# Gated linear attention in a two-block kernel: head norms' roots and reciprocals taken per token on 128x8 numbers and spread by diagonal products

## The chip, the cores and the metric

One core of one Trainium2 chip runs the whole program. The metric is the device time of one execution in microseconds (us); the kernel before has been run three times. TensorE is PE in the profile (its weight loads are PEld), VectorE is DVE, ScalarE is ACT, GpSimd is POOL and SyncE is SP. The profile is one execution taken by the hardware profiler, and Lnn in it is a line of the kernel.

## The reference, cut to what matters

The program computes two transformer blocks on 512 tokens of width 1024. The first block mixes tokens with gated linear attention (GLA, 4 heads of 128 values) and pooling, then has a mixture of 32 experts; the second has retention, a state space layer, differential attention and two feed-forward parts. The change touches one spot of the first block, the norm of each GLA head:

```python
def gla_output(o, g, w_norm):
    b_, _, n, _ = o.shape
    o = o.transpose(0, 2, 1, 3)
    o = o * lax.rsqrt(jnp.mean(o * o, axis=-1, keepdims=True) + EPS) * w_norm.astype(jnp.float32)
    gate = jax.nn.silu(g.astype(jnp.float32)).reshape(o.shape)
    return (o * gate).reshape(b_, n, GLA_WIDTH)
```

For every token and head, the 128 values of `o` are divided by the root of their mean square. So there are 512 x 4 roots and 512 x 4 reciprocals in the whole.

## The kernel before, in words

All five engines have a program of their own, written as functions that end in `_pe`, `_act`, `_dve`, `_pool` and `_sp`; they meet only by semaphores. Every engine executes its program in the order in which it is written, so an instruction that waits holds up all that stand behind it on its engine.

**Layout.** In the GLA stage an output tile has the 128 values of a head on the partitions and the 512 tokens along the row. The loop runs over `ht` (two pairs of heads) and within it over `d` (forward and backward); the four passes are `ci` = 0 to 3. The two heads of a pair (`hl` = 0, 1) gather their output `("o", ht, hl)` in two of the eight PSUM banks over both directions.

**A pass** (`gla_pe` L1565, `gla_act` L1667, `gla_dve` L1696) is: transposes of the decayed keys (`kut`); scores; on DVE the mask (L1711) and the decays of the next pass (`decay_dve`, two subtractions 128x768 and 128x512); on PE the products of the scores with the values; then the 11 chunk states in three groups of 4, 4 and 3 (`("u", ci, i)` products on PE, then one copy and `scalar_tensor_tensor`s 128x256 on DVE); then on DVE the products with the next pass's decays (`decay_products`), and on PE the products of the states with the queries, which wait for the last state.

**Side work.** Between the parts of a pass each engine calls `step()`, six times per pass at the same places on PE, ACT and DVE. A step advances one generator of the list `jobs` by one `yield`, and then one of the list `slow`. The norm of a pair of heads (`head_norm_pe` L1629, `head_norm_act` L1639, `head_norm_dve` L1653) is such a job: for the first pair it runs in the six steps of pass 2, here called A to F (before the transposes, before the scores, before the score-value products, after the first states, after the second states, before the state products). For the second pair there is no pass left, so `finish_all` (L1626, L1693, L1739) calls step after step until both lists are empty; these steps are called A' to G'. The `slow` list holds at that time the modulation products `ada_pe` (L885 to L915: two halves of four products with a 128x512 right side, then the four small products `adat`), with the copy between them on ACT (`ada_act`) and the addition after them on DVE (`add_ada` L933), and the state space layer's transposes (`s5_turn_pe`, products with KC as the left side in the profile).

**The norm before.** Step A: ACT squares both heads out of PSUM into `sqo`. Step B: PE multiplies by `ones` from the left, 128x512, so that every partition of a bank holds each token's sum (`sumsq_pe` L810); DVE makes mean plus EPS from it (`root1_dve` L818, 128x512); ACT takes the root in place (`root2_act` L823, 128x512). Steps D and E, one head in each: DVE takes the reciprocal (`root3_dve` L827, 128x512), multiplies the head's bank by it, gives the bank back, and multiplies by the norm's weight and the gate. PE takes the pair's banks off the list `inuse` in step D.

**Banks.** `bank()` (L257) hands out the eight PSUM banks in turn and skips those on `inuse`; `claim()` (L269) waits until those who read the bank's last content have given it back. A product can so be held up by a reader that has nothing to do with it.

**After the stage.** ACT's `out_act` (L1926) begins with a wait for DVE's and PE's notes `("all", "gla end")`. DVE's `out_dve` (L1940) begins with small operations on `SM` and `MOD` and then splits the mixed rows and the weights into high and low parts; PE's `out_pe` (L1956) begins with the modulation products 10 and 11 and then the output projection, which needs the low parts. POOL works through the set-up of the state space layer (`s5_pool`) beside all this, in tensor-by-tensor products from SBUF to SBUF. SP issues the weight loads in a fixed order (`fetch` L443); each waits until PE is done with the piece nine before it, so the loads of `w_out` and of modulation 11 wait for modulation 9 and 10.

Of the kernel before, what the change touches and what calls it, by code (L numbers as in the profile page):

```python
# [9 lines left out]
ALU = mybir.AluOpType  # L10
ACT = mybir.ActivationFunctionType
AX = mybir.AxisListType

EPS = 1e-6
# [324 lines left out]
def build(nc, ins, out):  # L339
# [10 lines left out]
    SM = sb("SM", [128, 256])  # L350
# [10 lines left out]
    PB = [PS[:, i * 512:(i + 1) * 512] for i in range(8)]  # L361
    hm_d = nc.dram_tensor("hm_scratch", (512, 1024), F32).ap()
    row_d = nc.dram_tensor("row_scratch", (2048, 1024), F32).ap()
    ident = KC[:, 0:128]
    ones = KC[:, 128:256]
# [20 lines left out]
    def pe(*key):  # L386
        return s_pe, at_pe[key]

    def dve(*key):
        return s_dve, at_dve[key]  # L390

    def act(*key):
        return s_act, at_act[key]
# [30 lines left out]
    def bank_of(name):  # L424
        return PB[banks[name]] if name in banks else PB[0]
# [376 lines left out]
    def sumsq_act(q, tag, src, nk, T, sq, there=None):  # L802
        for k in range(nk):
            if there is not None:
                q.wait_ge(*dve(*there, k))
            if k >= 2:
                q.wait_ge(*pe("sumsq", tag, k - 2))
            q.act(sq[k % 2][:, 0:T], src(k), ACT.Square, ("square", tag, k))

    def sumsq_pe(p, tag, nk, T, sq, mat=None, held=()):  # L810
        b = p.bank(("sumsq", tag), held)
        for k in range(nk):
            p.wait_ge(*act("square", tag, k))
            if k == 0:
                p.claim(("sumsq", tag))
            p.mm(PB[b][:, 0:T], ones if mat is None else mat, sq[k % 2][:, 0:T], k == 0, k == nk - 1, ("sumsq", tag, k))

    def root1_dve(v, tag, nk, T, r_, scale):  # L818
        v.wait_ge(*pe("sumsq", tag, nk - 1))
        v.ts(r_, bank_of(("sumsq", tag))[:, 0:T], scale, EPS, ALU.mult, ALU.add, ("var", tag))  # L820
        v.free(("sumsq", tag))

    def root2_act(q, tag, r_):  # L823
        q.wait_ge(*dve("var", tag))
        q.act(r_, r_, ACT.Sqrt, ("root", tag))

    def root3_dve(v, tag, r_):  # L827
        v.wait_ge(*act("root", tag))
        v.recip(r_, r_, ("rms", tag))
# [735 lines left out]
    def gla_pe(p):  # L1565
# [60 lines left out]
        p.finish_all()  # L1626
        p.note(("all", "gla end"))

    def head_norm_pe(p, ht, OB):  # L1629
        yield  # L1630
        for hl in range(2):
            sumsq_pe(p, ("head", ht, hl), 1, 512, [sqo[hl]])
        yield
        yield
        for b in OB:
            p.inuse.remove(b)
        yield

    def head_norm_act(q, ht):  # L1639
        for hl in range(2):  # L1640
            q.wait_ge(*pe("o", 2 * ht + 1, hl))
            q.wait_ge(*pe("poolw", 3))
            if ht:
                q.wait_ge(*pe("sumsq", ("head", 0, hl), 0))
            sumsq_act(q, ("head", ht, hl), lambda k: bank_of(("o", ht, hl))[:, :], 1, 512, [sqo[hl]])
        yield
        for hl in range(2):
            root2_act(q, ("head", ht, hl), ro[hl])
        yield
        yield  # L1650
        yield

    def head_norm_dve(v, ht):  # L1653
        yield
        for hl in range(2):
            root1_dve(v, ("head", ht, hl), 1, 512, ro[hl], 1.0 / 128)
        yield
        yield
        for hl in range(2):
            h4 = 2 * ht + hl  # L1660
            root3_dve(v, ("head", ht, hl), ro[hl])
            v.tt(ro[hl], bank_of(("o", ht, hl))[:, :], ro[hl], ALU.mult)
            v.free(("o", ht, hl))
            v.stt(GX[:, h4, :], ro[hl], C("glan"), GX[:, h4, :], ALU.mult, ALU.mult)
            yield
# [359 lines left out]
    o = 8500  # L2025
# [2495 lines left out]
```

## Time and profile before

| what | value |
|---|---|
| three runs, median (lowest to highest) | 2923.93 us (2920.68 to 2927.28) |
| the profiled execution, its own time | 2925.58 us |
| its span, first to last instruction | 2923.8 us |
| PE busy in the span | 2769.2 us (95%) |
| DVE busy | 1581.8 us (54%) |
| ACT busy | 1141.1 us (39%) |
| POOL busy | 248.9 us (9%) |
| mean granted clock of PE | 0.972 of full speed |

The GLA stage runs from about 188 us to 316 us, and the output projection begins at about 325 us. A share of busy time over the whole span says little of this stage; it is read from the order of time there. In a row of the order of time, the first number is the start in us from the span's start, the second the length of the group in us, then engine, line, operation, output<-input, shapes and count, and in brackets how long the engine stood idle before it and who released it. PE records two matmuls for one f32 product, so x8 is four products. PEclk is the clock that PE was granted, as a share of 2.4 GHz: 0.50 is 1.2 GHz.

### The profile page before, as it was taken

The page shows a single profiled execution, that of the slowest core. Times are in us where ns is not written, and L with a number is a line of the kernel's source. Part 1 is how long each engine was busy: PE and PEld are TensorE (multiplying, and loading weights), DVE is VectorE, ACT ScalarE, POOL GpSimd, SP SyncE. Part 2 cuts the span into 40 slices and gives each one's busy share as a digit, 9 for nine tenths or more (in the row PEclk, how much of TensorE's full clock was granted, in tenths as well). Part 3 has the DMA queues.
Part 4 walks back from the last instruction along what each step waited for, and adds up shares of the span by engine and source line. Part 5 has one row for each costly group of instructions (what it writes and reads, how often), then busy time and mean ns, then how long its engine had stood idle before and what let it go on. Part 6 is the DMA issues. An engine that isn't in the chain of part 4 may idle for free.

```text
span 2923.8 us, 33774 instructions
## 1 busy us (share of the span) xinstructions
PE 2769.2 (95%) x13072; PEld 1993.4 (68%) x13072; DVE 1581.8 (54%) x1981; ACT 1141.1 (39%) x1442; POOL 248.9 (9%) x241
## 2 busy tenths in 40 slices
PE   7987899999999999999989989999999999999998
PEld 4855575556655555556577758888887767888887
DVE  6557653556655545556453665443466566434446
ACT  4242313445554444445423234323344265322324
POOL 1064730000100000000000000000000000000000
PEclk9998989999999999999989989999999999999999
DMA  7244839999999999999863215332322211333210
GB/s 246 71 140 137 286 118 394 407 411 415 415 416 416 415 370 357 414 416 419 349 229 99 80 34 175 88 107 91 104 87 90 83 30 47 93 91 104 91 58 29
DMA packets 163226, 615.96 MB, mean 211 GB/s; under 512 B 15349, under 2 KB 33667, under 8 KB 112532
## 3 DMA queue, kind: packets, MB, share of 16 engines
q1 hardware_dynamic: 149232, 571.39, 52.0%
q0 software_dynamic: 9872, 30.84, 3.1%
q10 hardware_dynamic: 3956, 11.52, 1.1%
q8 instruction: 104, 1.70, 0.2%
q14 instruction: 62, 0.51, 0.1%
HBM read 596.88 MB, written 25.43 MB: 213 GB/s over the span
## 4 chain that ended last, share of the span: by engine, by line
PE 43%; DVE 4%; ACT 1%; DMA 1%; issue 1%; DVEq 0%; SPq 0%; ACTq 0%
PE ps L274 42%; DVE arena L194 1%; DMA arena<-row_scratch 1%; DVE arena L217 1%; PE ps L292 1%; DVE arena_r L205 0%; DVE arena L205 0%; DVE ring_r L480 0%; ACT arena L239 0%; DVE arena L213 0%; ACT wunits L470 0%; PE ps L286 0%; DVE arena L199 0%; DVE H L194 0%; DVE arena L201 0%
## 5 line engine op out<-in xcount | busy, mean ns | idle before, releaser
L274 PE MATMUL ps<-arena_r,wunits 128*128 128x512 f32 (+1 forms) x3520 | 1097.5, 393 | 10.9 <-DVE arena_r L194 5.7
L480 DVE TENSOR_TENSOR ring_r<-ring,wunits 128x1024 fp32r<-128x1024 f32 (+1 forms) x513 | 614.4, 1219 | 631.7 <-ACT wunits L470 619.7
L470 ACT ACTIVATE wunits<-ring 128x1024 fp32r<-128x1024 f32 (+1 forms) x513 | 529.6, 1049 | 716.5 <-PE ps L274 684.8
L274 PEld LDWEIGHTS ps<-arena_r,wunits 128*128 128x128 f32 x3520 | 661.7, 190 | 157.3 <-issue 12.0
L274 PE MATMUL ps<-arena_r,ring_r 128*128 128x512 f32 (+1 forms) x1760 | 687.2, 390 | 0.0
L274 PE MATMUL ps<-wunits,arena_r 128*128 128x512 f32 x1792 | 511.4, 398 | 3.7 <-ACT wunits L470 3.7
L274 PEld LDWEIGHTS ps<-wunits,arena_r 128*128 128x128 f32 x1792 | 333.7, 188 | 89.6 <-ACT wunits L470 11.1
L274 PEld LDWEIGHTS ps<-arena_r,ring_r 128*128 128x128 f32 x1760 | 333.2, 189 | 69.5
L274 PE MATMUL ps<-ring,arena 128*64 128x512 f32 (+2 forms) x1408 | 352.7, 587 | 14.5 <-issue 5.7
L274 PE MATMUL ps<-arena 128*64 128x512 f32 (+10 forms) x1436 | 250.5, 423 | 30.0 <-ACT arena L239 8.4
L274 PEld LDWEIGHTS ps<-ring,arena 128*64 128x64 f32 (+1 forms) x1408 | 118.5, 144 | 201.9 <-issue 180.6
L274 PE MATMUL ps<-ring_r,arena_r 128*128 128x512 f32 x716 | 238.8, 395 | 18.1 <-DVE ring_r L480 17.5
L274 PEld LDWEIGHTS ps<-arena 64*128 64x128 f32 (+4 forms) x1436 | 135.1, 182 | 112.9 <-issue 63.5
L239 ACT ACTIVATE arena<-ps 128x512 f32<-128x512 f32 (+5 forms) x211 | 127.4, 604 | 194.3 <-PE ps L274 111.1
L194 DVE TENSOR_TENSOR arena_r<-ps,arena_r 128x1024 fp32r<-128x1024 f32 (+1 forms) x34 | 39.5, 1162 | 287.4 <-ACT arena_r L239 287.0
L274 PEld LDWEIGHTS ps<-ring_r,arena_r 128*128 128x128 f32 x716 | 132.9, 188 | 57.8 <-DVE ring_r L480 29.2
L292 PEld LDWEIGHTS ps<-KC,arena 128*128 128x128 f32 (+3 forms) x730 | 84.9, 165 | 60.7 <-issue 47.4
L480 DVE TENSOR_TENSOR arena_r<-arena,wunits 128x1024 fp32r<-128x1024 f32 x90 | 108.7, 1223 | 30.1 <-ACT wunits L470 29.8
L194 POOL TENSOR_TENSOR ring<-ring 128x512 f32<-128x512 f32 (+5 forms) x90 | 108.3, 1203 | 174.1 <-DVE ring L194 124.3
L239 ACT ACTIVATE arena<-ps,arena 128x512 f32<-128x512 f32 (+4 forms) x97 | 63.3, 653 | 151.9 <-PE ps L274 134.9
L292 PE MATMUL ps<-KC,arena 128*128 128x128 f32 (+3 forms) x730 | 103.8, 281 | 19.3 <-DMA arena<-in_x 12.3
L239 ACT ACTIVATE arena<-arena 128x512 f32<-128x512 f32 (+5 forms) x108 | 63.8, 591 | 130.5 <-DVE arena L194 89.5
(191 smaller groups left out, 1895.4 us busy)
## 6 DMA issues: line engine op xcount, KB each, us to landing
ring<-in_w_gu SPq DMA_DIRECT2D x163, 1024.0 KB, 16.8
ring<-in_w_down SPq DMA_DIRECT2D x125, 1024.0 KB, 16.4
arena<-in_w_gu SPq DMA_DIRECT2D x93, 1024.0 KB, 16.2
ring<-in_w_ada SPq DMA_DIRECT2D x48, 512.0 KB, 5.5
ring<-in_ffn_w_gate SPq DMA_DIRECT2D x44, 512.0 KB, 3.7
ring<-in_ffn_w_up SPq DMA_DIRECT2D x44, 512.0 KB, 3.7
ring<-in_ffn_w_down SPq DMA_DIRECT2D x40, 512.0 KB, 3.6
ring<-in_diff_w_qkv SPq DMA_DIRECT2D x24, 512.0 KB, 3.7
```

Of the source, the lines that this page charges most:

```text
L194: self.inc(self.e.tensor_tensor(o, x, y, op), key)
L217: self.inc(self.e.tensor_reduce(o, x, AX.X, op), key)
L239: self.inc(self.e.activation(o, x, f, **kw), key)
L274: ins = self.e.matmul(o, l_, r_, start=start, stop=stop, skip_group_check=True)
L292: ins = self.e.transpose(o, x, self.ident[0:k, 0:k])
L470: q.inc(q.e.activation(h, raw, ACT.Copy), (st.tag, "hi", i))
L480: q.inc(q.e.tensor_tensor(lo, raw, h.bitcast(F32), ALU.subtract), (st.tag, "lo", i))
```

## The change

`head_norm_pe` now has the sums come out with the tokens on the partitions: for each head four products with a 128x128 tile of squares on the left and two columns of `ones` on the right, all in one bank `("hs", ht)`. DVE makes mean plus EPS from every second of the 16 columns, 128x8 into `hroot` (columns 244 to 251 of `SM`), ACT takes the root of these 128x8, DVE the reciprocal of the 128x8, and then DVE multiplies the identity by one column at a time, 128x128, eight times, into `ro`: diagonal matrices. PE multiplies them by `ones` from the left, eight products 128x128 into two banks `("hr", ht, hl)`, which spreads each token's number over all partitions again. ACT copies these banks to `ro`, and DVE's last two operations per head are as before. In steps: squares A, sums B, mean and root B, reciprocal and diagonals C, spread and copies D, last operations E and F; PE takes the pair's banks off `inuse` in F, two steps later than before.

```diff
+    hroot = SM[:, 244:252]
+
     def head_norm_pe(p, ht, OB):
         yield
+        b = p.bank(("hs", ht))
         for hl in range(2):
-            sumsq_pe(p, ("head", ht, hl), 1, 512, [sqo[hl]])
+            p.wait_ge(*act("head square", ht, hl))
+            if hl == 0:
+                p.claim(("hs", ht))
+            for m in range(4):
+                at = 8 * hl + 2 * m
+                p.mm(PB[b][:, at:at + 2], sqo[hl][:, m * 128:(m + 1) * 128], ones[:, 0:2], at == 0, at == 14,
+                     ("hs", ht) if at == 14 else None)
+        yield
+        yield
+        for hl in range(2):
+            b = p.bank(("hr", ht, hl))
+            p.wait_ge(*dve("hdiag", ht, hl))
+            p.claim(("hr", ht, hl))
+            for m in range(4):
+                ms = slice(m * 128, (m + 1) * 128)
+                p.mm(PB[b][:, ms], ones, ro[hl][:, ms], m == 0, m == 3, ("hr", ht, hl) if m == 3 else None)
         yield
         yield
         for b in OB:
...
             q.wait_ge(*pe("o", 2 * ht + 1, hl))
             q.wait_ge(*pe("poolw", 3))
             if ht:
-                q.wait_ge(*pe("sumsq", ("head", 0, hl), 0))
-            sumsq_act(q, ("head", ht, hl), lambda k: bank_of(("o", ht, hl))[:, :], 1, 512, [sqo[hl]])
+                q.wait_ge(*pe("hs", 0))
+            q.act(sqo[hl], bank_of(("o", ht, hl))[:, :], ACT.Square, ("head square", ht, hl))
+        yield
+        q.wait_ge(*dve("hvar", ht))
+        q.act(hroot, hroot, ACT.Sqrt, ("hroot", ht))
+        yield
         yield
         for hl in range(2):
-            root2_act(q, ("head", ht, hl), ro[hl])
-        yield
-        yield
+            q.wait_ge(*pe("hr", ht, hl))
+            q.copy(ro[hl], bank_of(("hr", ht, hl))[:, :], ("hrms", ht, hl))
+            q.free(("hr", ht, hl))
         yield
 
     def head_norm_dve(v, ht):
         yield
+        v.wait_ge(*pe("hs", ht))
+        v.ts(hroot, bank_of(("hs", ht))[:, 0:16:2], 1.0 / 128, EPS, ALU.mult, ALU.add, ("hvar", ht))
+        v.free(("hs", ht))
+        yield
+        v.wait_ge(*act("hroot", ht))
+        v.recip(hroot, hroot)
         for hl in range(2):
-            root1_dve(v, ("head", ht, hl), 1, 512, ro[hl], 1.0 / 128)
+            for m in range(4):
+                v.ts(ro[hl][:, m * 128:(m + 1) * 128], ident, hroot[:, 4 * hl + m:4 * hl + m + 1], None, ALU.mult, None,
+                     ("hdiag", ht, hl))
         yield
         yield
         for hl in range(2):
             h4 = 2 * ht + hl
-            root3_dve(v, ("head", ht, hl), ro[hl])
+            v.wait_ge(*act("hrms", ht, hl))
             v.tt(ro[hl], bank_of(("o", ht, hl))[:, :], ro[hl], ALU.mult)
             v.free(("o", ht, hl))
             v.stt(GX[:, h4, :], ro[hl], C("glan"), GX[:, h4, :], ALU.mult, ALU.mult)
```

## Rows read from the trace of the kernel before

**Rows 1.** Stretches: busy us (count) of PE, PEld, DVE, ACT, POOL; PEclk, DMA share, GB/s

```profile
274.00:278.00 4.00, 0.00 (x0) 0.00 (x0) 3.97 (x2) 0.00 (x0) 0.00 (x0) 0.50 0.00 0
```

**Rows 2.** Order of time, PE, pass 2

```profile
256.38 1.02 PE L274 MATMUL ps<-BPT,KC 128*128 128x512 f32 x2
257.33 1.07 PE L274 MATMUL ps<-ring,CW 128*32 128x512 f32 x8
...
270.96 0.70 PE L274 MATMUL ps<-arena 64*128 64x256 f32 x2 [2.51 <-DVE arena L194]
278.06 1.23 PE L274 MATMUL ps<-arena 64*128 64x256 f32 x4 [6.40 <-DVE BPT L194]
...
281.01 3.68 PE L274 MATMUL ps<-arena 64*128 64x64 f32 x32
```

**Rows 3.** Order of time, DVE, pass 2

```profile
261.40 3.25 DVE L194 TENSOR_TENSOR arena<-arena 128x768 f32<-128x768 f32 x2
...
266.83 3.35 DVE L213 RECIPROCAL arena<-arena 128x512 f32<-128x512 f32 x1
...
279.36 1.51 DVE L205 SCALAR_TENSOR_TENSOR arena<-arena,ps 128x256 f32<-128x256 f32 x3 [0.57 <-PE ps L274]
280.98 1.75 DVE L194 TENSOR_TENSOR arena<-arena 128x768 f32<-128x768 f32 x2
```

**Rows 4.** Order of time, DVE and ACT, the second pair's norm

```profile
302.00 0.60 ACT L239 ACTIVATE BPT<-ps 128x512 f32<-128x512 f32 x1
...
304.92 3.35 DVE L213 RECIPROCAL arena<-arena 128x512 f32<-128x512 f32 x1
308.31 0.69 DVE L194 TENSOR_TENSOR arena<-ps,arena 128x512 f32<-128x512 f32 x1
...
314.47 0.88 DVE L205 SCALAR_TENSOR_TENSOR arena<-BPT,COLS,arena 128x512 f32<-128x512 f32 x1
```

**Rows 5.** Order of time, PE, from the second pair's norm to the output projection

```profile
301.21 1.05 PE L274 MATMUL ps<-SM,arena 128*128 128x2 f32 x8
...
314.58 3.47 PE L274 MATMUL ps<-ring,CW 128*32 128x512 f32 x16 [3.19 <-DVE BPT L194]
...
321.62 3.83 PE L274 MATMUL ps<-ring,CW 128*32 128x512 f32 x12 [0.27 <-DMA ring<-in_w_ada]
...
327.51 0.73 PE L274 MATMUL ps<-arena_r,wunits 128*128 128x512 f32 x2 [1.16 <-DVE arena_r L194]
```

**Rows 6.** Operations by line and form: count | busy us, mean ns of one | idle before

```profile
L199 DVE TENSOR_SCALAR arena<-KC,SM 128x128 f32<-128x128 f32 x28 | 8.0, 287 | 1.0
L201 DVE TENSOR_SCALAR SM<-ps 128x8 f32<-128x8 f32 x7 | 1.2, 166 | 4.4 <-PE ps L274 3.9
```

**Rows 7.** Order of time, DVE, a root of 128x8 numbers in the router

```profile
392.93 0.20 DVE L213 RECIPROCAL SM<-SM 128x8 f32<-128x8 f32 x1 [0.28 <-ACT SM L239]
```

**Rows 8.** Order of time, DVE, small operations beside POOL after the GLA stage

```profile
315.66 1.47 DVE L199 TENSOR_SCALAR SM<-MOD 128x8 f32<-128x8 f32 x1
...
317.37 1.76 DVE L209 CAST SM<-MOD 128x8 fp32r<-128x8 f32 x1
319.16 0.17 DVE L209 CAST SM<-MOD 128x8 fp32r<-128x8 f32 x1
```

**Rows 9.** Order of time, POOL, tensor products beside both norms

```profile
261.31 1.06 POOL L194 TENSOR_TENSOR ring<-ring 128x512 f32<-128x512 f32 x1
...
268.14 1.26 POOL L194 TENSOR_TENSOR ring<-ring 128x512 f32<-128x512 f32 x1
...
304.97 0.68 POOL L194 TENSOR_TENSOR ring<-ring 128x256 f32<-128x256 f32 x1
...
317.18 1.91 POOL L194 TENSOR_TENSOR ring<-ring 128x1024 f32<-128x1024 f32 x1
...
326.99 2.72 POOL L194 TENSOR_TENSOR ring<-ring 128x1024 f32<-128x1024 f32 x1
```

**Rows 10.** Order of time, SP, loads that wait for modulation 9

```profile
308.76 1.66 SPq L457 DMA_DIRECT2D ring<-in_w_out  x3
```

## The prediction

> **What bounds the kernel now.** I read the stretches first, then the order of time engine by engine around the two norms. 95% busy PE says little here: in the GLA stage PE waits for DVE. In pass 2 it stands idle 2.51 and 6.40 us until DVE gives back the two output banks of the first pair [rows 2]; from 274 to 278 us it does nothing and its clock is at 0.50, the lower of its two levels [rows 1], so that what follows runs at half rate (the 32 records at 281.01 take 3.68 us). DVE meanwhile has no gap but 0.57 us [rows 3]: masks, decays, states, and two reciprocals of 3.35 us. Its third group of states ends at 279.36 + 1.51 = 280.87, and PE's state products start at 281.01 [rows 2, 3]. So what sets the end of pass 2 is DVE's string of work, with PE's answers in it. For the second pair nothing is left to hide the norm: squares, sums, roots, two reciprocals and two pairs of products follow each other from 301.2 to 315.6 [rows 4, 5, 8], DVE again the engine that works throughout. Behind it DVE's small operations and splits release PE's output projection at 327.51 [rows 5].
>
> The third thing to see is POOL. It runs tensor products from 261.31 to 269.4 beside the first norm (six of them left) and from 304.97 to 326.99 + 2.72 = 329.7 beside the second (three of 128x256, six of 128x512, six of 128x1024) [rows 9]. A DVE reciprocal beside them takes 3.35 us as elsewhere [rows 3, 4]. But a 128x8 `tensor_scalar` at 315.66 takes 1.47 us and a 128x8 cast 1.76, where the next cast takes 0.17 [rows 8]: the cast began 0.19 us after a POOL product of 1.91 us did, and ended with it (319.13 against 319.09) [rows 8, 9]. Two decay subtractions take 3.25 us beside POOL and 1.75 without [rows 3]. DVE operations that read only SBUF, in one or two tensors, are thus held until POOL's running product ends; the reciprocal, of all of them, is not.
>
> **The change part by part.** 0.2% of this time is 5.8 us, about what a measurement can tell from none; that is the bar for "faster" and "slower" below.
>
> *Sums and small numbers.* On PE eight small products replace two of 128x512. Four of the new shape take 1.05 us [rows 5], so 2.1; those removed took 1.02 each [rows 2]: nothing. On DVE mean and EPS fall from two operations (0.69 each by the product of that size [rows 4]) to one of 0.17 [rows 6], and root and reciprocal become a trip of 0.28 and 0.20 [rows 7]. That removes 2 x 3.35 of reciprocal per pair and about 1.2 us of DVE; with ACT's roots gone too, about 8 us of serial work per pair.
>
> *Diagonals.* Added are eight `tensor_scalar` 128x128 from SBUF with a column as factor: 0.287 us each where POOL rests [rows 6], 2.5 us with gaps. Beside POOL no row shows this form. Lower bound: free, 2.5 us. Upper bound: each waits out one product, that is for the first pair six turns of 1.06 + 0.1 and two free ones, for the second three turns of 0.7 and five of 1.16. I take the upper, by the nearest row, the 128x8 `tensor_scalar` of 1.47. Between them lies two per turn, as the casts did it [rows 8]; but POOL has its next product ready at once, and where a cast of 0.17 that ended 0.04 us after POOL's product could be followed by a second, a diagonal of 0.287 ends later and more likely leaves the turn to POOL.
>
> The Trainium skill ("SBUF — State Buffer", section "Who interferes with whom") states that `tensor_scalar`, `copy` and `cast` from SBUF can take VectorE's second port, that this port is locked for a whole instruction, and that whichever engine issues first blocks the other. By that rule it is one diagonal per product and the sum below stands; by the row of the two casts it is two, and the sum ends 4 us lower (third rival).
>
> *First pair, pass 2.* The masks end at about 262 (the scores' bank is now that of modulation 5, whose copy ends some 0.7 us later than the scores could start). Diagonals end at 262 + 6 x 1.16 = 269.0. Decays, now without POOL, 1.75, four state operations of 0.5: 273.0. Here the later return tells. With four banks on the list, PE's next modulation half falls on the bank of the first states, and the second group's products on the banks of the first group and of the spread, so both start only now: 1.07 us [rows 2] and about 1.1, or 1.7 (half of the 3.47 at 314.58 [rows 5]) and 2.2 at the lower clock. Second states 2.0, one head's last two operations 0.69 + 0.75 to 0.88 [rows 4], third states 1.55: the end is 280.3 to 282.2, against 280.87. The two bank waits of 8.9 us are gone, but they had covered nothing that DVE does not still need. I take +0.5. The spread's eight products (2 us) and ACT's two copies (0.60 each [rows 4]) lie beside DVE's decays; without that cover they would cost 3 us.
>
> *Second pair.* Sums end at 304.2, diagonals start at 305.0 and end at 305.0 + 3 x 0.7 + 5 x 1.16 = 312.9. Two things are queued behind them. On PE, the spread of the second head stands ahead of modulation 8's small products and all of modulation 9. On DVE, the last two operations of both heads stand behind the addition that needs those small products. So: spread 314.0, small products 1.05, addition 315.3 at the earliest, about 316 with the hand-overs; then 0.69 + 0.88 per head, each second one (two SBUF inputs) held by a 128x1024 product: end at 321, against 315.6. Not all of that is lost. DVE's next eight operations took from 315.66 to 327.4 because each was held by one of POOL's six big products; POOL has now done four of these. Its last ends at about 327, then come 1.2 + 0.8 + 0.7 uncovered, and the second low part is there at 329.8: +2.3. On SP, the three loads at 308.76 [rows 10] wait for modulation 9 and so move to about 315.7, with the loads of modulation 11 behind them; PE ends modulation 11 at about 328 (before 321.62 + 3.83 = 325.45), just inside. POOL's own queue only loses 0.1 us a turn. I take +2.3, bounds +2 and +4.
>
> *Sum.* +0.5 + 2.3 = +2.8 us. PE is nearly gapless from 327.5 to the experts, so nothing swallows it. On the profiled execution's 2925.58 that makes 2928.4; the median of the runs shown lies 1.65 lower, 2926.7 on it. I say 2927. The forecast's own range is +1 to +5: 2925 to 2929.
>
> **The rivals.**
>
> *No hold on the diagonals: faster.* If this form passes beside POOL as the reciprocal does, diagonals end at 264.6 and 307.5, the first stage gains 4 us (its decays then meet POOL and take 3.25), the second 2: 6 us, 2918 on the median. For it: no row shows the form beside POOL. Against: the 1.47. Should in addition the two bank waits of 8.9 us count in full, it would be up to 9; DVE's single gap of 0.57 speaks against that.
>
> *The wait for the diagonals slows PE: slower.* In the tail PE does 1 us of work in the 7 us up to 312.9. After 3.19 us of idling at 314.58 it ran 16 records in 3.47 us, not 2.1 [rows 2, 5]. At the lower clock the second spread costs +1, small products +0.9, modulation 9 +1.3, its small products +0.9, modulation 10 +1.3: PE then ends modulation 11 at 331.5 to 333 and becomes the last to arrive, +4 to +6 in the tail, and +1.3 in pass 2: +6 to +7, 2930.5 on the median. It decides once the half clock lasts into modulation 9, since the slack on PE is only 1.8 us (328 against 329.8). For it: the clock row of the same kind of wait [rows 1]. Against: in the tail the waits are broken by the first spread.
>
> *Two diagonals per turn.* They end at 267 and 309.6; -2 in the first stage, +0.5 in the second: -1.5, 2922.5. For it the second cast of 0.17, against it the longer operation.
>
> *The change does not do what it says.* The later return could leave PE as late as before, on other banks. By the order in which banks are handed out it partly does; that is in the forecast.
>
> **How the numbers follow.** Forecast 0.45, all "same" but 0.04 slower; two per turn 0.15, same; no hold 0.14, faster; bank waits in full 0.03, faster; slow PE 0.23, slower. That is faster 0.17, same 0.56, slower 0.27. The range takes in the no-hold case at its 2918 and the slow PE up to 2932.
>
> **What would show it.** Right, if DVE's 128x128 `tensor_scalar` beside POOL take about 1.1 us from 262 to 269 and 0.7 to 1.1 from 305 to 313, PE's waits of 2.51 and 6.40 are replaced by waits for the diagonals and the states, the third states end near 281, and DVE stands idle near 313 to 316 until the addition. If these operations take 0.29 us, the first rival has it. If the row of modulation 9 shows half rate near 316, the second. The prediction is wrong if the output projection starts over 4 us away from 330, or if time moves outside 255 to 332 us.

## The result, and the profile after

The changed kernel takes 2935.89 us (median of 20 runs, 2926.27 to 2945.21), the kernel before 2925.24 (20 runs beside it, 2920.68 to 2931.45): 1.003 of it, with an interval of 1.002 to 1.0041. That is slower by 10.7 us, and above the 2932 at which the forecast's range ends.

The profiled execution is one of the shortest of the changed kernel (2927.02 us, span 2924.9; the kernel before 2925.58). So its span tells little of the loss, and its GLA stage has to be read. First DVE, pass 2 and then the tail (the stretch of the second pair, up to the output projection) in order of time, against [rows 3, 4]:

```profile
262.20 4.37 DVE L199 TENSOR_SCALAR arena<-KC,SM 128x128 f32<-128x128 f32 x4
266.61 3.33 DVE L199 TENSOR_SCALAR BPT<-KC,SM 128x128 f32<-128x128 f32 x4
...
277.65 2.03 DVE L205 SCALAR_TENSOR_TENSOR arena<-arena,ps 128x256 f32<-128x256 f32 x4 [3.65 <-PE ps L274]
...
281.37 1.51 DVE L205 SCALAR_TENSOR_TENSOR arena<-arena,ps 128x256 f32<-128x256 f32 x3
...
306.86 2.45 DVE L199 TENSOR_SCALAR arena<-KC,SM 128x128 f32<-128x128 f32 x4
309.35 4.71 DVE L199 TENSOR_SCALAR BPT<-KC,SM 128x128 f32<-128x128 f32 x4
317.73 0.17 DVE L936 TENSOR_TENSOR MOD<-ps,COLS 128x8 f32<-128x8 f32 x1 [3.67 <-PE ps L274]
...
321.82 1.93 DVE L205 SCALAR_TENSOR_TENSOR arena<-BPT,COLS,arena 128x512 f32<-128x512 f32 x1
...
331.35 1.49 DVE L194 TENSOR_TENSOR arena_r<-arena,arena_r 128x512 fp32r<-128x512 f32 x2
```

The diagonals last from 262.20 to 269.94 and from 306.86 to 314.06, about 1 us each. That is the hold: while POOL's products run, a diagonal that has to wait ends 0.08 to 0.09 us behind one of them, so one passes per product. The last of the second pair beside its neighbour, DVE's row and POOL's:

```profile
312.92 1.14 DVE L199 TENSOR_SCALAR BPT<-KC,SM 128x128 f32<-128x128 f32 x1
312.88 1.10 POOL L194 TENSOR_TENSOR ring<-ring 128x512 f32<-128x512 f32 x1
```

DVE then stands 3.65 us in pass 2 for state products, whose third states end at 282.88, and 3.67 us in the tail for the addition. The reciprocals of [rows 3, 4] are gone, and the norm ends at 323.75, where it ended at 315.35 [rows 4]. The first two low parts are there at 332.84 (331.35 + 1.49); in the kernel before it was 327.45.

The same tail on PE, against [rows 5]:

```profile
306.08 3.45 PE L274 MATMUL ps<-ring,CW 128*32 128x512 f32 x16
309.46 1.28 PE L274 MATMUL ps<-arena,KC 128*128 128x128 f32 x8
314.12 2.08 PE L274 MATMUL ps<-BPT,KC 128*128 128x128 f32 x8 [3.38 <-DVE BPT L199]
315.99 1.71 PE L274 MATMUL ps<-SM,arena 128*128 128x2 f32 x8
317.62 3.64 PE L274 MATMUL ps<-ring,CW 128*32 128x512 f32 x16
322.00 1.87 PE L274 MATMUL ps<-SM,arena 128*128 128x2 f32 x8 [0.74 <-ACT arena L239]
323.80 3.39 PE L274 MATMUL ps<-ring,CW 128*32 128x512 f32 x16
329.04 1.05 PE L274 MATMUL ps<-ring,CW 128*32 128x512 f32 x4 [1.84 <-DMA ring<-in_w_ada]
...
333.90 1.05 PE L274 MATMUL ps<-ring,CW 128*32 128x512 f32 x4 [0.29 <-DMA ring<-in_w_ada]
334.88 0.73 PE L274 MATMUL ps<-arena_r,wunits 128*128 128x512 f32 x2
```

Behind the wait for the second head's diagonals stand modulation 8's small products (315.99), modulation 9 (317.62), its small products (322.00) and modulation 10 (323.80), all at half rate: the windows of that stretch give PE's clock (third number from the end) as 0.50, its lower level.

```profile
315.00:320.00 5.00, 5.00 (x26) 3.19 (x29) 2.13 (x3) 0.60 (x1) 4.76 (x4) 0.50 0.10 36
320.00:325.00 5.00, 4.26 (x24) 2.18 (x20) 4.67 (x5) 1.44 (x2) 4.84 (x3) 0.50 0.77 262
```

SP's queue shows what that leads to, against [rows 10]:

```profile
309.94 11.71 SPq L457 DMA_DIRECT2D ring<-in_w_out  x4
321.70 5.90 SPq L457 DMA_DIRECT2D ring<-in_w_ada  x4
```

The four `w_out` loads take 11.71 us because they wait for modulation 9, and behind them the first load of modulation 11 goes out at 321.70, 0.44 us after modulation 9 ended. The other three wait for parts of modulation 10. The last, the first row below, goes out as modulation 10 ends (323.80 + 3.39 = 327.19); the second row is the same load in the kernel before, where modulation 10 waits for the norm [rows 5] and ends at 318.05:

```profile
327.23 0.37 SPq L457 DMA_DIRECT2D ring<-in_w_ada  x1
318.07 0.37 SPq L457 DMA_DIRECT2D ring<-in_w_ada  x1
```

PE is through with modulation 11 at 334.95 and starts the output projection, 9.5 us later than in the kernel before (325.38). There PE then waited 1.16 us for the second low part [rows 5], so the projection's second group of products comes 8.2 us later (335.68 against 327.51). DVE had the low parts at 332.84: PE and the loads were last, DVE not far ahead.

### The profile page after: what moved, and what is told of

It is laid out like the page before. It is cut to its first block, busy times and chain, and to the rows that moved or that the text cites. A ratio compares the mean times of both kernels' runs of the same rounds, so it can differ in the third digit from the quotient of the medians.

```text
span 2924.9 us, 33900 instructions
## 1 busy us (share of the span) xinstructions
PE 2774.9 (95%) x13128; PEld 1998.5 (68%) x13128; DVE 1577.3 (54%) x1993; ACT 1141.3 (39%) x1444; POOL 247.1 (8%) x241
## 4 chain that ended last, share of the span: by engine, by line
PE 44%; DVE 4%; ACT 1%; DMA 1%; issue 1%; DVEq 0%; SPq 0%; ACTq 0%
PE ps L274 43%; DVE arena L194 1%; DMA arena<-row_scratch 1%; PE ps L292 1%; ACT arena L239 1%; DVE arena_r L205 0%; DVE ring_r L480 0%; DVE arena L217 0%; ACT wunits L470 0%; PE ps L286 0%; DVE arena L213 0%; DVE arena L199 0%; DVE arena L205 0%; DVE H L194 0%; ACT arena_r L239 0%
## 5 line engine op out<-in xcount | busy, mean ns | idle before, releaser
L274 PE MATMUL ps<-arena_r,wunits 128*128 128x512 f32 (+1 forms) x3520 | 1096.6, 393 | 10.1 <-DVE arena_r L194 4.5
## 6 DMA issues: line engine op xcount, KB each, us to landing
ring<-in_w_gu SPq DMA_DIRECT2D x163, 1024.0 KB, 16.6
```

The source lines that it names most:

```text
L274: ins = self.e.matmul(o, l_, r_, start=start, stop=stop, skip_group_check=True)
```

## The experiments

Every run is set against runs of the kernel before on the same chip. The second column has the difference of the medians in us and the ratio with its 95% interval; an interval that takes in 1 shows no difference. Modulation 9's end, the first load of modulation 11 behind it and the first product of the output projection are us in each run's one profiled execution, whose own time is the last column.

| run | to the kernel before [interval] | mod. 9 ends | first load | output projection | execution |
|---|---|---|---|---|---|
| before | | 309.59 | 310.46 | 325.38 | 2925.58 |
| h2_before_again | | 311.57 | 312.64 | 327.71 | 2927.43 |
| after | +10.7, 1.003 [1.002, 1.0041] | 321.26 | 321.70 | 334.88 | 2927.02 |
| e1_again | +11.4, 1.0033 [1.0019, 1.0048] | 326.28 | 326.72 | 345.92 | 2942.18 |
| e2_act_diag | -2.6, 0.9993 [0.9982, 1.0004] | 311.42 | 312.04 | 326.98 | 2921.98 |
| e3_first_only | +6.1, 1.0025 [1.0016, 1.0035] | 321.65 | 322.09 | 335.61 | 2934.97 |
| e4_second_only | +15.1, 1.0047 [1.0035, 1.0059] | 324.99 | 325.43 | 343.57 | 2942.39 |
| f1_wide_sums | +5.6, 1.0023 [1.0008, 1.0037] | 321.74 | 322.18 | 337.49 | 2931.84 |
| f2_fill | +10.0, 1.0037 [1.0024, 1.0049] | 320.97 | 321.59 | 333.99 | 2931.00 |
| f3_late3 | +1.0, 1.0004 [0.999, 1.0018] | 313.39 | 314.16 | 331.65 | 2926.42 |
| f5_e3_turn | +3.2, 1.0013 [1.0001, 1.0025] | 311.38 | 311.99 | 327.52 | 2930.95 |
| f6_before_turn | +4.0, 1.0012 [1.0002, 1.0021] | 320.57 | 321.00 | 334.26 | 2931.48 |
| g1_pool_waits | -1.4, 0.9994 [0.9982, 1.0006] | 309.86 | 310.48 | 323.29 | 2930.64 |
| g2_act_pool | +5.9, 1.0013 [0.9999, 1.0027] | 315.27 | 315.89 | 328.87 | 2934.82 |
| g3_late_fill | +3.0, 1.0011 [0.9999, 1.0024] | 314.28 | 315.01 | 332.00 | 2931.97 |
| h1_late1 | +14.2, 1.0039 [1.0026, 1.0052] | 324.68 | 325.12 | 342.95 | 2941.05 |
| g4_late_pool | +4.6, 1.0012 [1.0003, 1.0022] | 315.60 | 316.05 | 332.41 | 2929.85 |

In all 17 executions the first load goes out 0.43 to 1.07 us after modulation 9's end, and the output projection starts 12.4 to 19.2 us after that. In five of them (before, h2, f5, g3, g4) the last wait, ahead of its first or second group, is for DVE's low parts; in the other twelve PE comes straight from modulation 11.

**e1_again**: the changed kernel once more, with no edit.

> The changed kernel once more, for a second profile and its time beside the variants. Theory H (the hold): DVE's diagonals wait out POOL's products, PE and the modulation products wait behind them, and PE goes to its lower clock; so the output projection starts near 335 us (325.4 before) in every execution, and the time is 6 to 11 us above the kernel before. Theory R (the rest): the GLA stage alone does not make the time; executions of equal start of the output projection differ by 10 us and more in a later stage, so this profile can show a different time with the same 335.

It lost as much, and this time the profile caught a long execution (the diagonals by line and form: count, busy us, mean ns; then PE in order of time):

```profile
L199 DVE TENSOR_SCALAR BPT<-KC,SM 128x128 f32<-128x128 f32 x4 | 5.5, 1381 | 0.1
L199 DVE TENSOR_SCALAR arena<-KC,SM 128x128 f32<-128x128 f32 x4 | 4.3, 1073 | 0.1
```

```profile
319.13 2.08 PE L274 MATMUL ps<-BPT,KC 128*128 128x128 f32 x8 [4.51 <-DVE BPT L199]
...
322.64 3.64 PE L274 MATMUL ps<-ring,CW 128*32 128x512 f32 x16
...
339.14 1.92 PE L274 MATMUL ps<-ring,CW 128*32 128x512 f32 x4 [4.71 <-DMA ring<-in_w_ada]
342.27 3.72 PE L274 MATMUL ps<-ring,CW 128*32 128x512 f32 x8 [1.20 <-DMA ring<-in_w_ada]
```

Here PE ran the sums at half rate too, the diagonals started 2.15 us later, and that was enough to miss all but one of POOL's 128x256 products (668 ns), to stand beside its 128x512 ones (1134 ns) and, at the end, to meet the first of 1.9 us: 10.1 us instead of 7.2. The loads, now from 326.7 to 332.4, ran beside POOL's store of 2 MB and took longer (DMA issues from 325 to 346 us: count, KB each, median us to landing):

```profile
ring<-in_w_ada SPq DMA_DIRECT2D x4, 512.0 KB, 9.7
s_ww<-ring POOLq DMA_DIRECT2D x1, 2048.0 KB, 10.4
```

In the profile of after the last of them landed 6.6 us after its issue, here 11.8. That the store is the reason is not shown by a run of its own; in the two other executions whose last load of modulation 11 went out after 328 us (e4, h1) it took 10.6 and 12.6 us.

So one mechanism gives 334.9 in one execution and 345.9 in another; that the output projection would start near 335 in all was wrong.

**e2_act_diag**: ACT writes the diagonals, as copies of the identity with the column as scale.

```diff
-                v.ts(ro[hl][:, m * 128:(m + 1) * 128], ident, hroot[:, 4 * hl + m:4 * hl + m + 1], None, ALU.mult, None,
-                     ("hdiag", ht, hl))
+                q.act(ro[hl][:, m * 128:(m + 1) * 128], ident, ACT.Copy, ("hdiag", ht, hl),
+                      scale=hroot[:, 4 * hl + m:4 * hl + m + 1])
```

> One part undone: the eight diagonals per pair are written by ACT (identity copied with the column as scale) and not by DVE; all else as in the changed kernel. Theory H: nothing waits for POOL's products there; the third states of pass 2 end near 275 us (282.9 after, 280.9 before), the diagonals of the second pair end near 308 (314 after), and the output projection starts near 317 to 321; time 5 to 9 us below the kernel before, 12 to 18 below the changed one. Theory C (only the later return of the banks and the longer chain of small steps cost): the times stay within 3 us of the changed kernel, since this edit leaves both as they are. Theory R: within 4 us of the kernel before, whatever the start of the output projection.

The loss is gone (14.0 below the changed kernel on the same chip), so the diagonals on DVE, with what waits for them, are its cause. But against the kernel before the time is not distinguishable, where the theory had 5 to 9 less. Two rows, PE's and DVE's in order of time, show where that went:

```profile
321.12 5.94 PE L274 MATMUL ps<-ring,CW 128*32 128x512 f32 x16 [6.05 <-DMA ring<-in_w_ada]
```

```profile
321.99 4.63 DVE L194 TENSOR_TENSOR arena_r<-arena,arena_r 128x512 fp32r<-128x512 f32 x2
326.55 3.40 DVE L480 TENSOR_TENSOR ring_r<-ring,wunits 128x1024 fp32r<-128x1024 f32 x1
```

Modulation 11, which waits for its loads, ends at 327.06 (before 325.45), and POOL's last product, beside which two low parts take 4.63 us instead of 1.49, at 328.86 (before 329.71). The norm was not what they waited for.

**e3_first_only, e4_second_only**: the new norm for one pair, the old functions for the other.

```diff
-            p.jobs.append(head_norm_pe(p, ht, OB))
+            p.jobs.append((head_norm_pe if ht == 0 else head_norm_old_pe)(p, ht, OB))
```

> Only the first pair of heads has the new norm, the second has that of before. Theory H, with the stages adding up: pass 2 ends 2 us later (third states at 282.9 against 280.9), the output projection starts near 327.5, the time is 1 to 3 us above the kernel before. A rival in which the first norm alone (the banks given back later, PE at half clock from 270 to 286) carries the loss: 6 to 10 us above.

> Only the second pair of heads has the new norm, the first has that of before. Theory H: the end of pass 2 as before (280.9), the output projection starts 6 to 7.5 us later than before, near 332, the time is 5 to 9 us above the kernel before. The rival of the first norm: within 2 us of the kernel before.

+6.1 and +15.1 do not add up to +11. e4, with the new norm in the second pair alone, loses as much as the whole change or more (its interval, over six runs, overlaps those of after and e1), and its tail is that of e1: diagonals for 10.1 us, the last load at 331.07. So most of the loss sits in the tail. For e3 there is another reason: with one pair of each kind the turn of the banks comes out one further, and modulation 8's small products and modulation 9 fall on the second pair's output banks, which DVE gives back late (PE waits 3.20 and 4.53 us for them; e4 has no such wait, as PE takes the banks off `inuse` only behind these products). Two runs test that. **f5_e3_turn** is e3 with the turn set right, **f6_before_turn** the kernel before with the turn set wrong:

```diff
+        p.turn += 4
         p.finish_all()
```

(in f5 by 6).

> The kernel with the new norm for the first pair alone, as run before (2931.7), with one edit: ahead of the tail the turn of the output banks is set so that the modulations there get the banks that they have in the kernel before (modulation 9's small products and modulation 10 on the two output banks, not modulation 8's and 9). Theory turn (the 6 us of that run came from the banks): modulation 9 no longer waits 4.5 us for VectorE's products, the time is 2926 to 2929, 1 to 3 above the kernel before. Theory first pair (they came from the first pair itself, with TensorE at the lower clock from 250 to 268 us): no difference, 2930 to 2933.

> The kernel before with one edit: ahead of the tail the turn of the output banks moves on by four, so that modulation 8's small products and modulation 9 fall on the two output banks, as they did in the runs with the new norm in one pair alone (in the kernel before it is modulation 9's small products and modulation 10). Theory turn (this explains why the two single pairs cost more together than the whole change): modulation 8's small products wait for VectorE's product of the norm, modulation 9 too, the output projection starts at 328 to 333, and the time is 2928 to 2932, 2 to 6 above the kernel before. Theory no matter (these waits are hidden behind VectorE's norm anyway): 2925 to 2928.

f6 loses 4.0 us by that alone: PE's wait for the bank stands ahead of modulation 9, and the first load goes out at 321.00.

```profile
317.25 3.32 PE L274 MATMUL ps<-ring,CW 128*32 128x512 f32 x16 [4.53 <-DVE BPT L194]
```

f5 falls to +3.2, with a tail like that of the kernel before. The difference of 2.9 between e3 and f5 agrees with f6 but is within the two intervals. e3 and f6 show that a late modulation 9 costs time with no diagonal in the tail.

**f1_wide_sums**: 64 columns of ones in the sums, not two, in case narrow products let the clock fall.

```diff
-                p.mm(PB[b][:, at:at + 2], sqo[hl][:, m * 128:(m + 1) * 128], ones[:, 0:2], at == 0, at == 14,
+                p.mm(PB[b][:, at:at + 64], sqo[hl][:, m * 128:(m + 1) * 128], ones[:, 0:64], at == 0, at == 448,
```

> The changed kernel with one edit: the eight sum products of each pair take 64 columns of ones instead of two (a bank of 512 columns, of which VectorE reads every 64th). Four of them should take about 1.05 us as before. Theory clock (the second pair loses because TensorE runs at the lower of its clocks from the sums to modulation 9, and narrow products let it fall): sums and modulation 8 then run at the upper clock (16 products in about 1.9 us instead of 3.45), modulation 9 too (1.93 instead of 3.64), the output projection starts at 328 to 331 us instead of 335 to 346, and the time is 2927 to 2931, 5 to 10 below the changed kernel. Theory hold (VectorE's diagonals beside GpSimd and what is queued behind them, whatever the clock): no difference, 2935 to 2939. A third way, that TensorE's standing still in its waits lets the clock fall and the columns of the sums do not matter: modulation 8 at the upper clock but modulation 9 still at the lower one, 2932 to 2936.

In its profile the sums run at the upper clock, as in that of after, and modulations 8 and 9 at the lower one all the same (3.47 and 3.64). Its time lies between the kernels and its interval overlaps that of the changed kernel: nothing shown. The sums of the kernel before ran at half rate too in h2_before_again (2.03 and 1.84 us, not 1.10 and 1.02).

**f2_fill**: PE works while it waits for the diagonals.

```diff
+            for _ in range((2, 2)[hl]):
+                for m in range(4):
+                    p.mm(PB[b][:, m * 128:(m + 1) * 128], ones, ident, m == 0, m == 3)
             p.wait_ge(*dve("hdiag", ht, hl))
```

> The changed kernel with one edit: before each of the two waits for diagonals TensorE multiplies ones by the identity eight times (128x128) into the bank of the spread, which the spread then overwrites: 2.1 us of work at the upper clock, 3.5 at the lower, where it would stand 2.4 to 3.4 us. Theory clock (standing still there lets the clock fall, and the lower clock is what makes modulation 9, its small products and modulation 10 twice as long): the spread of the second head takes about 1.1 us, modulation 9 1.9 and modulation 10 1.9, the output projection starts at 329 to 333, and the time is 2928 to 2932. Theory hold (the clock costs nothing, the late diagonals do): the same as the changed kernel, 2935 to 2939. If the filling products themselves run at the lower clock and outlast the wait, it is slower, 2939 to 2942.

```profile
317.18 1.16 PE L274 MATMUL ps<-BPT,KC 128*128 128x128 f32 x8 [2.72 <-DVE BPT L199]
318.17 0.95 PE L274 MATMUL ps<-SM,arena 128*128 128x2 f32 x8
319.05 1.92 PE L274 MATMUL ps<-ring,CW 128*32 128x512 f32 x16
321.72 1.05 PE L274 MATMUL ps<-SM,arena 128*128 128x2 f32 x8 [0.74 <-ACT arena L239]
322.70 1.92 PE L274 MATMUL ps<-ring,CW 128*32 128x512 f32 x16
328.28 1.05 PE L274 MATMUL ps<-ring,CW 128*32 128x512 f32 x4 [3.66 <-DMA ring<-in_w_ada]
```

The clock is back behind the wait (modulation 9 in 1.92 us), and the kernel is no faster: the diagonals ended at 317.12, modulation 9 at 320.97, and modulation 11 waited for its loads as before. From the diagonals' end to modulation 9's end it is now 3.9 us, where after took 7.2, so the lower clock is worth some 3 us up to there, and 5.6 up to the end of modulation 10 (from the spread's start 7.44 us, 13.07 in after). Part of that is lost again in the wait for the loads, now 3.66 us and 1.84 in after; and the sums ran at half rate in this execution and the diagonals ended 3.1 later than in after, and over ten runs nothing was gained.

**f3_late3, h1_late1**: the second pair's spread, its copies and DVE's last operations three steps later, or one (the same two lines stand in the parts of ACT and DVE).

```diff
+        for _ in range(3 * ht):
+            yield
         for hl in range(2):
             b = p.bank(("hr", ht, hl))
```

> The changed kernel with one edit: for the second pair the spread, its copies and VectorE's last operations stand three steps later, so that on TensorE the small products of modulation 8 and all 16 products of modulation 9 come ahead of the wait for the diagonals. Theory queue (what costs is that modulations 8 to 11 and their loads stand behind the wait): the loads of modulation 11 go out at 312 to 318 instead of 322 to 327, TensorE has no wait over 1 us for them, the last operations of the norm end at 322 to 325 as before, the output projection starts at 329 to 332, and the time is 2927 to 2931. Theory hold (the end of VectorE's chain, moved by the held diagonals, sets the end whatever stands on TensorE): VectorE's end moves 0 to 2 us later, the output projection starts at 333 to 336, and the time is 2935 to 2940.

> The changed kernel with the second pair's spread one step later: only the eight small products of modulation 8 come ahead of the wait for the diagonals, modulation 9 stays behind it (three steps later, with modulation 9 ahead too, took 9 us off the changed kernel). Theory loads (what costs is that modulation 9 ends late, since the loads of modulation 11 go out 0.4 to 0.7 us after it): modulation 9 ends only 1 to 2 us earlier than in the changed kernel, the loads go out at 319 to 325, the output projection starts at 332 to 343, and the time is 2933 to 2937. Theory addition (what costs is that VectorE's last operations stand behind the addition that needs these small products): VectorE's norm ends 2 to 3 us earlier, the output projection starts at 328 to 331, and the time is 2926 to 2930.

Two things stand behind the wait: modulation 8's small products, which DVE's last operations need, and modulation 9, which the loads need. h1 moves the first ahead of it, f3 both. In f3 PE has modulation 9 done before it waits, the first load goes out at 314.16 (the last at 324.27, as modulation 10 still stands behind the wait), and nearly 10 us of the loss are gone, though the diagonals take 10.0 us:

```profile
311.46 1.93 PE L274 MATMUL ps<-ring,CW 128*32 128x512 f32 x16
313.32 1.16 PE L274 MATMUL ps<-arena,KC 128*128 128x128 f32 x8
317.10 2.07 PE L274 MATMUL ps<-BPT,KC 128*128 128x128 f32 x8 [2.62 <-DVE BPT L199]
```

In h1 DVE's norm ends at 324.2 (in e1, whose diagonals end as late, at 328.35), modulation 9 still ends late, and nothing is gained:

```profile
319.04 2.08 PE L274 MATMUL ps<-BPT,KC 128*128 128x128 f32 x8 [4.52 <-DVE BPT L199]
321.04 3.64 PE L274 MATMUL ps<-ring,CW 128*32 128x512 f32 x16
```

So it is modulation 9 and the loads behind it that are paid, not the addition. **g3_late_fill** adds eight filling products to f3, before the second head's wait.

> The changed kernel with the second pair's spread three steps later (2928.1 by itself) and eight products of ones by the identity before each wait for the second head's diagonals. Theory clock and queue together: with modulation 9 ahead of the wait and TensorE busy in it, modulation 10 and 11 run at the upper clock (1.9 us instead of 5.3 for 20 products), the output projection starts at 329 to 330 instead of 331.7, and the time is 2925 to 2928. Theory queue alone (the clock costs nothing that the loads do not hide): 2927 to 2930. If filling makes it worse: 2931 or more.

Modulation 10 goes from half to full rate and nothing is won.

**g1_pool_waits**: the diagonals stay on DVE, and POOL waits for them.

```diff
         for s_ in range(8):
+            if s_ == 6:
+                g.wait_ge(*dve("hdiag", 0, 1))
             power(g, GP[:, :, s_, :], PA, PI_, 7 - s_, 1, "s5 pm")
...
         while m_ < 64:
+            if m_ == 16:
+                g.wait_ge(*dve("hdiag", 1, 1))
```

> The changed kernel with two waits on GpSimd and nothing else: its last six 128x512 products in pass 2 wait until the first pair's diagonals are done, and its rounds of 128x512 and 128x1024 products in the tail until the second pair's are. The diagonals stay on VectorE. Theory hold (GpSimd's products make a diagonal take 0.7 to 1.4 us instead of 0.29, and all that follows is behind that): eight diagonals take 2.4 us in pass 2 and 2.4 to 4 in the tail, the third states end at 278 to 280, the second spread at 311, the output projection starts at 326 to 331, and the time is 2921 to 2926, 10 to 15 below the changed kernel although GpSimd ends its own chain 1 to 4 us later. Theory queue alone (it is enough that modulations 8 to 11 stand behind a wait, however long): the output projection starts at 331 to 335 and the time is 2928 to 2933. Theory GpSimd (its chain to the large store is itself what ends the stage, so that a stall of it is paid in full): 2936 to 2942.

By line and form (262 to 266 us), and POOL in order of time:

```profile
L199 DVE TENSOR_SCALAR BPT<-KC,SM 128x128 f32<-128x128 f32 x4 | 1.1, 286 | 0.1
L199 DVE TENSOR_SCALAR arena<-KC,SM 128x128 f32<-128x128 f32 x4 | 1.1, 286 | 0.1
```

```profile
265.52 8.13 POOL L194 TENSOR_TENSOR ring<-ring 128x512 f32<-128x512 f32 x6 [6.18 <-DVE BPT L199]
...
306.09 23.76 POOL L194 TENSOR_TENSOR ring<-ring 128x512 f32<-128x512 f32 x12 [1.45 <-DVE BPT L199]
```

A diagonal of the first pair takes 286 ns, and so do the second head's four in the second pair; the first head's four, which still stand beside 128x256 products that were not made to wait, take 591 ns on average. The second pair's eight end at 306.01, and the time is back at that of the kernel before. The stall of 1.45 us costs POOL nothing that is seen: its chain ends at 329.85, and at 330.1 in the profile of after. This is the clearest proof of the hold: same instructions, same engine, same order, without the neighbour.

**g2_act_pool, g4_late_pool**: two tries at a version that beats both. g2 is e2 with POOL's six 128x1024 products behind DVE's first two low parts; g4 is g1 with f3's later spread.

```diff
+            if m_ == 32:
+                g.wait_ge(*dve("parts", "mix", 1))
```

> The kernel with the diagonals on ScalarE (2923.0, 2.6 below the kernel before), with one wait more: GpSimd's six 128x1024 products wait until VectorE has the first two low parts of the output projection. Theory hold (what that kernel saved, some 8 us of VectorE's work per pair, it lost again because the small operations and splits behind the norm are held by these six products): the eight operations behind the norm take about 3 us in place of 12, the low parts are there at 320 instead of 326 to 330, the output projection starts at 326 to 327 and no longer waits for its second low part, and the time is 2918 to 2922. Theory loads (modulation 11's transfers end at 326 whatever VectorE does): the output projection starts at 326 to 328 and the time is 2921 to 2924. Theory GpSimd (its store and the loads behind it move by some 8 us and are paid): 2926 to 2932.

> Both changes that helped, together, in the changed kernel: GpSimd waits for the diagonals of either pair (2924.4 by itself, 1.4 below the kernel before), and the second pair's spread stands three steps later (2928.1 by itself). Theory hold and loads: modulation 9 ends at 304 to 308, the loads of modulation 11 go out at 305 to 309, the output projection starts at 319 to 324, and the time is 2919 to 2923, 3 to 7 below the kernel before. Theory cover (with the diagonals free nothing waits for modulation 9, so the two do not add): 2923 to 2927.

g2 frees the first two low parts (1.49 us, at 322.8) but POOL stands 4.96 us and ends at 338.85, and later splits are held instead. They do not hold up PE: in g2's profile the projection waits for modulation 11's loads and its second group starts 2.2 us later than in the kernel before. What its +5.9 comes from is not shown, and its interval takes in 1. In g4 modulation 9 ends later than in g1, because the sums, modulation 8 and its small products ran at half rate, and DVE waits 5.85 us behind them. The two gains do not add up; no version measured is shown to be faster than the kernel before.

**h2_before_again**: the kernel before, for a second look at it.

> The kernel before, unchanged, for a second look at it. Theory loads: modulation 9 ends at 310 to 314, the loads of modulation 11 go out at 310 to 315, the output projection starts at 325 to 328, in this execution as in the first. If its tail varies as that of the changed kernel does (334.9 and 345.9 in two executions), the output projection starts over 4 us away from 325.

Its tail moves by 2.3 us where the changed kernel's moved by 11: what it queues behind its norm is only modulation 10 and the last three loads (3.00 us of wait, where [rows 5] have 3.19).

## Why the prediction was wrong

*The hold on the diagonals*: right. One diagonal per product, 7.74 and 7.20 us where 7.0 and 7.9 were taken (the 7.0 counts six turns and leaves out the two free diagonals); "No hold" and "Two diagonals per turn" are out. The measured rows agree with the rule of the Trainium skill ("SBUF — State Buffer", "Who interferes with whom") that the forecast cited: 286 ns without a neighbour (g1) and 1.07 to 1.38 us with one (e1).

*First pair, +0.5*: about right. The third states end at 281.6 on average over nine profiles with the new norm and the diagonals held (e1, e3, f1, f2, f3, f5, g3, h1 and after), at 280.46 over the four with the old one: +1.1, with overlapping spreads (279.7 to 283.3 and 279.8 to 280.9). The first pair alone measures +3.2 us (f5), with an interval from 0.3, and the output projection of its profile starts no later than that of h2_before_again (327.52, 327.71); where the rest comes from stays open. The banks did wait for the states, as the forecast said of the later return; undoing that part alone was not tried.

*Second pair, +2.3 with bounds +2 and +4*: the step that failed. It said that PE would end modulation 11 "at about 328, just inside", and that DVE's second low part at 329.8 would set the end. In the profile of after PE ended it at 334.95 (345.99 in e1) and the low part came at 332.84: both are past the upper bound, and PE is last. The output projection started at 334.88 and 345.92, over 4 us from 330, the forecast's own sign of being wrong.

The term that was mis-sized is the work that PE has queued behind the second head's diagonals: the spread, modulation 8's small products, modulation 9, its small products and modulation 10, whose end releases the last load of modulation 11. At the upper clock this string takes 7.35 us from the spread's start to the end of modulation 10 (307.72 to 315.07 in e2, 306.17 to 313.52 in g1). Counted from the forecast's 312.9 that gives 320.3, and with the 7.4 us from there to the end of modulation 11 in the kernel before (318.05 to 325.45) it gives 327.7, the forecast's 328. In after the string took 13.07 us, at half rate (314.12 to 327.19). So the sum put the lower clock at nothing and left it to a rival, on the ground that "the waits are broken by the first spread". Of the 7.0 us that PE's end was off, 5.7 are the clock's in this execution, and 1.2 are diagonals that ended at 314.06, not 312.9. DVE's part was too small as well: the addition came at 317.73 where about 316 was taken, the norm ended at 323.75 and not 321, the low part 3.0 us late.

*The rival "The wait for the diagonals slows PE"* came nearest: it has PE end modulation 11 at 331.5 to 333 and so become the last to arrive, and modulation 9 showed the half rate that was to be its sign (317.62). But its price was too low (+6 to +7 for 10.7), and that the clock is the whole loss is not shown: f2 gave it back behind the wait and its time did not fall, while moving modulation 9 (f3) or freeing the diagonals (g1, e2) took away 10 to 14 us. How much of the loss is the clock's in an average execution stays open. The forecast put the queue on PE down as one late end among several; it is one chain through SP: modulation 9 ended 11.7 us later than in the kernel before, the first load went out 11.2 later and the last 9.2 later, and PE was done with modulation 11 9.5 later. In the long execution the diagonals ended 5.0 us later still, and the loads ran beside POOL's store.

*PE gapless to the experts, "so nothing swallows it"*: not so. Of the 8.2 us at the projection's second group, 7.5 are left at a DVE operation of the router (417.99 in before, 425.50 in after), 4.3 at a later one (439.80, 444.06) and 1.1 at the end of the span; in the long execution 19.2 become 20.2, 18.6 and 16.6. And the router adds its own: in g1, g2 and f5 PE's clock stays at 0.50 from 400 to 425 us, where in the kernel before it is back at 1.00 by 410, and these profiles lose 6 to 7 us there against it. So g1's profiled execution is long although its projection starts first, and a single profile's total does not measure the change.

## What to carry to other kernels

A wait that is added to an engine's queue is priced by the latest thing queued behind it, and that thing may live on another queue: here modulations 9 and 10 on PE free the ring for loads that SP issues, and from the end of modulation 10 it was another 7.4 us in the kernel before, and 7.8 after, until the last load was used. For each step moved, follow it to the last buffer that it frees, add the span from there to the end of the load's consumer from the trace of before, and price the PE work in between at the lower clock too where a wait stands ahead of it. Replacing one long operation by many short ones is dear where a neighbour holds the engine once for each instruction; having that neighbour wait (g1), or giving the short ones to an engine that is not held (e2), took it away here.

## What was not expected of the hardware

ACT wrote the diagonals beside the same POOL products in 0.43 us each (four in 1.70 us), for both pairs alike (e2). A start 2.15 us later cost 2.9 us more of hold, as POOL's products grow from 0.67 to 1.9 us in that stretch. And executions of one kernel differ by PE's clock from the norm's sums on: these, of either form, took about 1.0 or 1.85 us per head in two executions of the same kernel (after and e1, before and h2).
